# Attention with q and k stored in each dilation's token order, loaded in groups of four tiles, and one software pipeline over pairs of heads

## Time and profile before

| quantity | value |
|---|---|
| time, median of three | 3639.0 us |
| profiled execution: its own time, span | 3632.92 us, 3631.3 us |
| TensorE busy, share of the span | 3100.3 us, 85% |
| projection of q and k: its last PSUM copy begins, next stage's first load | 311.74 us, 318.42 us |
| TensorE busy in 160 to 315 us | 151.71 of 155 us |
| attention: first load issued, first scores, last store issued | 476.43, 489.32, 954.80 us |
| stores of o at dilation 1: two in a row | 607.56, 616.75 us |
| stores of o at the start: third, fourth, fifth, sixth | 532.30, 543.22, 552.41, 561.60 us (second: 515.64) |
| stores of o at dilation 4, one-block tiles | 662.44, 669.77 us |
| TensorE busy, granted clock, 656 to 836 us (dilation 4) | 176.31 of 180 us, 1.00 |
| TensorE busy, granted clock, 836 to 953 us (dilation 16) | 111.83 of 117 us, 1.00 |
| scores matmul, 128 x 256, dilation 1 (520 to 620) and 4 (660 to 780) | 397 ns, 667 ns |
| scores matmul, 128 x 128, dilation 16 (820 to 940) | 423 ns |
| scores weight load, 520 to 620, 660 to 780, 820 to 940 | 195, 317, 307 ns |
| VectorE: scores pass and copy, one block | 289 ns (two a pair), 420 ns |
| ScalarE: exponentials, one block; copy of o | 394 ns (two a pair), 598 ns (one a tile) |
| a store of q or k, issue to landing | 3.8 to 5.6 us |

### The profile page before, as it was taken

One profiled execution on the slowest core, in us unless ns is written; L12 is line 12 of the kernel. 1 busy time (PEld: TensorE's weight loads), 2 busy tenths in 40 slices (PEclk: granted clock), 3 DMA queues, 4 the chain that ended last, 5 costly groups with the idle time before them and its releaser, 6 DMA issues. The chain is left out here.

```text
span 3631.3 us, 55897 instructions
## 1 busy us (share of the span) xinstructions
PE 3100.3 (85%) x14810; PEld 2558.5 (70%) x14811; DVE 1700.1 (47%) x2974; ACT 1391.8 (38%) x2160; POOL 1074.6 (30%) x1242
## 2 busy tenths in 40 slices
PE   7898759999699579966684999999999999999990
PEld 6786548878587457745573888888888878888870
DVE  3111345444576125535643555555456555455436
ACT  2100125435343125522012545555455555455442
POOL 1000010000022001212474444455455554444434
PEclk9999879999899799977797999999999999999995
DMA  3221160201465412233245787887878888778755
GB/s 128 75 71 54 70 220 28 74 22 34 141 192 164 138 48 81 82 125 118 76 122 215 216 237 216 248 243 230 235 233 255 276 246 237 223 226 234 215 133 204
DMA packets 187055, 579.32 MB, mean 160 GB/s; under 512 B 34506, under 2 KB 66130, under 8 KB 159698
## 3 DMA queue, kind: packets, MB, share of 16 engines
q1 hardware_dynamic: 126098, 368.79, 29.1%
q0 software_dynamic: 55216, 186.28, 21.4%
q10 hardware_dynamic: 5648, 23.07, 1.7%
HBM read 425.30 MB, written 152.77 MB: 159 GB/s over the span
## 5 line engine op out<-in xcount | busy, mean ns | idle before, releaser
L101 PE MATMUL exp_gu<-exp_gu_hi,exp_xt_hi 128*128 x1280 | 516.2, 403 | 48.6 <-DVE exp_xt_lo L2227 40.6
L103 PE MATMUL exp_gu<-exp_gu_hi,exp_xt_lo 128*128 x1280 | 502.2, 392 | 0.0
L102 PE MATMUL exp_gu<-exp_gu_lo,exp_xt_hi 128*128 x1280 | 500.1, 391 | 0.0
L2217 DVE TENSOR_TENSOR exp_gu_lo<-exp_raw_gu,exp_gu_hi (+1 forms) x128 | 293.4, 2293 | 287.5 <-ACT exp_gu_hi L2150 285.3
L101 PEld LDWEIGHTS exp_gu<-exp_gu_hi,exp_xt_hi 128*128 128x128 f32 x1280 | 242.0, 189 | 106.7 <-issue 61.3
L2150 ACT ACTIVATE exp_gu_hi<-exp_raw_gu (+1 forms) x128 | 244.7, 1912 | 109.9 <-issue 82.5
L579 PE MATMUL attn_s_ps<-attn_k_t,attn_q_t 128*128 128x256 f32 (+1 forms) x768 | 265.5, 478 | 24.6 <-DMA attn_v_dil<-v 24.6
L103 PEld LDWEIGHTS exp_gu<-exp_gu_hi,exp_xt_lo 128*128 128x128 f32 x1280 | 241.0, 188 | 52.4
L2286 POOL DMA_INDIRECT acc<-exp_out,exp_put_rows x160 | 261.8, 1636 | 49.9 <-issue 45.9
L102 PEld LDWEIGHTS exp_gu<-exp_gu_lo,exp_xt_hi 128*128 128x128 f32 x1280 | 241.6, 189 | 45.7
L101 PE MATMUL exp_y<-exp_dn_hi,exp_ht_hi 128*128 x640 | 264.7, 414 | 5.1 <-DVE exp_ht_lo L2232 5.1
(11 more groups left out here) (335 smaller groups left out, 6433.0 us busy)
## 6 DMA issues: line engine op xcount, KB each, us to landing
exp_raw_gu<-in_exp_gate SPq DMA_DIRECT2D x64, 1024.0 KB, 5.1
exp_raw_gu<-in_exp_up SPq DMA_DIRECT2D x64, 1024.0 KB, 9.4
exp_raw_dn<-in_exp_down SPq DMA_DIRECT2D x64, 1024.0 KB, 10.1
o<-attn_o_sb SPq DMA_DIRECT2D x48, 256.0 KB, 2.1
mix_o_in<-o SPq DMA_DIRECT2D x48, 256.0 KB, 5.7
xv_x_in<-in_x SPq DMA_DIRECT2D x16, 512.0 KB, 3.7
attn_v_dil<-v SPq DMA_DIRECT2D x8, 1024.0 KB, 17.9
mix_x_in<-in_x SPq DMA_DIRECT2D x16, 512.0 KB, 4.4
```

The source lines that it names most:

```text
L101: pe.matmul(out, a_hi, b_hi, start=first, stop=False)
L102: pe.matmul(out, a_hi, b_lo, start=False, stop=False)
L103: return pe.matmul(out, a_lo, b_hi, start=False, stop=last)
L2217: dve.tensor_tensor(by_chunk(gu_lo, s, part), raw_chunk(s, part), f32(by_chunk(gu_hi, s, part)), ALU.subtract).then_inc(gu_cut, 1)
```

```diff
...
-        out = st.sb("out", [P, 2, NG, GRP])
+        out = st.sb("out", [P, 2, len(PATTERNS), T])
...
+                nb = len(PATTERNS)
                 lead(act, out_ready)
-                lead(act, *stored, by=8)
+                lead(act, *stored, by=8 * nb)
                 with act.Fori(0, steps) as i:
                     for u, (scale, dram) in enumerate(((-(HD ** -0.5), qt_dram), (1.0, kt_dram))):
                         t = 2 * i + u
                         act.wait_ge(acc_ready, done(t))
-                        act.wait_ge(stored[u], loaded(i - 1))
-                        act.activation(out[:, u, :, :], acc[:, u, :, :], ACT.Copy, scale=scale).then_inc(out_ready, 1)
+                        act.wait_ge(stored[u], nb * loaded(i - 1))
+                        for b, (_, dil) in enumerate(PATTERNS):
+                            tokens = acc[:, u, :, :].rearrange("p g n -> p (g n)")
+                            last = act.activation(out[:, u, b, :].rearrange("p (n r i) -> p n r i", r=dil, i=P),
+                                                  tokens.rearrange("p (n i r) -> p n r i", r=dil, i=P),
+                                                  ACT.Copy, scale=scale)
+                        last.then_inc(out_ready, 1)
                         act.wait_ge(out_ready, done(t))
-                        act.dma_start(dram[ds(i, 1), :, :].rearrange("a p n -> p (a n)"),
-                                      out[:, u, :, :].rearrange("p g n -> p (g n)")).then_inc(stored[u], 16)
+                        for b in range(nb):
+                            act.dma_start(dram[b][ds(i, 1), :, :].rearrange("a p n -> p (a n)"), out[:, u, b, :])\
+                                .then_inc(stored[u], 16)
                 for u in range(2):
...
     tiles = [(b, dil, m, 1 if m < dil else 2) for b, (_, dil) in enumerate(PATTERNS) for m in range(NT)]
     assert all(window // dil == P for window, dil in PATTERNS)
     branches = len(PATTERNS)
+    J = GRP // P
+    groups = len(tiles) // J
+    total = PAIRS * len(tiles)
+    RING, PROBS, PT = 4, 6, 3
+    LT, LV, LO = 3, 4, 5
     with Stage(nc, "attn") as st:
-        q_t = st.sb("q_t", [P, 2, PAIRS, T])
-        k_t = st.sb("k_t", [P, PAIRS, T])
-        v_dil = st.sb("v_dil", [P, 2, NT, AW])
+        q_t = st.sb("q_t", [P, RING, 2, PAIRS, GRP])
+        k_t = st.sb("k_t", [P, RING, PAIRS, GRP])
+        v_t = st.sb("v_t", [P, RING, J, AW])
         bias = st.sb("bias", [P, 2, HEADS, 2 * P])
         dist_i = st.sb("dist_i", [P, 2 * P], I32)
-        probs = st.sb("probs", [P, 2, HEADS, 2 * P])
+        probs = st.sb("probs", [P, PROBS, 2, 2 * P])
         stats = st.sb("stats", [P, 4, 2, HEADS])
-        p_t = st.sb("p_t", [P, 2, 2, 2, P])
+        p_t = st.sb("p_t", [P, PT, 2, 2, P])
         o_sb = st.sb("o_sb", [P, 2, AW])
         s_ps = st.ps("s_ps", [P, PAIRS, 2, 256])
         pt_ps = st.ps("pt_ps", [P, 2, 2, 256])
         o_ps = st.ps("o_ps", [P, 2, AW])
-        cleared, half_cleared = st.sem("cleared"), st.sem("half_cleared")
-        group_loaded = [st.sem(f"group_loaded{n}") for n in range(NG)]
-        v_loaded = {b: st.sem(f"v_loaded{b}") for b in range(1, branches)}
+        low_cleared, high_cleared = st.sem("low_cleared"), st.sem("high_cleared")
+        group_loaded = [st.sem(f"group_loaded{r}") for r in range(RING)]
...
-        def run(scores, finish, tail=None):
-            for t in range(len(tiles) + 1):
-                for c in range(PAIRS):
-                    if t < len(tiles):
-                        scores(t, c)
-                    if t:
-                        finish(t - 1, c)
-                if t and tail is not None:
-                    tail(t - 1)
-        def tokens(dil, m, count=P, back=0):
-            first = (m // dil) * P * dil + m % dil - back * P * dil
-            return ds(first, count, dil)
+        def tokens(dil, m):
+            return ds((m // dil) * P * dil + m % dil, P, dil)
...
-                pool.memset(q_t[HD:, 0, :, :], 0.0).then_inc(cleared, 1)
-                pool.wait_ge(cleared, 1)
+                for r in range(RING):
+                    pool.memset(q_t[HD:, r, 0, :, :], 0.0).then_inc(low_cleared, 1)
+                pool.wait_ge(low_cleared, RING)
                 for b in range(branches):
...
             def _(pe):
-                def scores(t, c):
-                    b, dil, m, blocks = tiles[t]
-                    if c == 0 and b == 0 and m % (GRP // P) == 0:
-                        pe.wait_ge(group_loaded[m * P // GRP], 64)
-                    if t >= 1:
-                        pe.wait_ge(sm_ready, PAIRS * (t - 1) + c + 1)
+                def keys(t, c):
+                    g, j = divmod(t, J)
+                    return k_t[:, g % RING, c, j * P:(j + 1) * P]
+                def scores(n):
+                    t, c = divmod(n, PAIRS)
+                    g, j = divmod(t, J)
+                    _, dil, _, blocks = tiles[t]
+                    if c == 0 and j == 0:
+                        pe.wait_ge(group_loaded[g % RING], 64 * (g // RING + 1))
+                    if t < J * RING and c == 0 and j == 0:
+                        pe.wait_ge(low_cleared, g + 1)
+                        pe.wait_ge(high_cleared, g + 1)
+                    if n >= PAIRS:
+                        pe.wait_ge(sm_ready, n - PAIRS + 1)
                     for half in range(2):
-                        last = pe.matmul(s_ps[:, c, half, 0:blocks * P], q_t[:, half, c, tokens(dil, m)],
-                                         k_t[:, c, tokens(dil, m, blocks * P, blocks - 1)], start=True, stop=True)
+                        q = q_t[:, g % RING, half, c, j * P:(j + 1) * P]
+                        if blocks == 2 and dil == 1 and j:
+                            last = pe.matmul(s_ps[:, c, half, :], q, k_t[:, g % RING, c, (j - 1) * P:(j + 1) * P],
+                                             start=True, stop=True)
+                        else:
+                            for k in range(blocks):
+                                last = pe.matmul(s_ps[:, c, half, k * P:(k + 1) * P], q,
+                                                 keys(t - dil * (blocks - 1 - k), c), start=True, stop=True)
                     last.then_inc(s_ready, 1)
-                def values(t, c):
-                    b, dil, m, blocks = tiles[t]
-                    pe.wait_ge(pt_copied, PAIRS * t + c + 1)
+                def transposes(n):
+                    t, c = divmod(n, PAIRS)
+                    pe.wait_ge(p_ready, n + 1)
+                    if n >= 2:
+                        pe.wait_ge(pt_copied, n - 1)
+                    for half in range(2):
+                        for k in range(tiles[t][3]):
+                            last = pe.transpose(pt_ps[:, n % 2, half, k * P:(k + 1) * P],
+                                                probs[:, n % PROBS, half, k * P:(k + 1) * P], ident[:, :])
+                    last.then_inc(pt_ready, 1)
+                def values(n):
+                    t, c = divmod(n, PAIRS)
+                    _, dil, _, blocks = tiles[t]
+                    pe.wait_ge(pt_copied, n + 1)
                     if c == 0 and t >= 2:
                         pe.wait_ge(o_copied, t - 1)
-                    if c == 0 and m == 0 and b:
-                        pe.wait_ge(v_loaded[b], 16 * (NT // dil))
                     for half in range(2):
                         h = 2 * c + half
                         for k in range(blocks):
-                            last = pe.matmul(o_ps[:, t % 2, h * HD:(h + 1) * HD], p_t[:, c % 2, half, k, :],
-                                             v_dil[:, b % 2, m - dil * (blocks - 1 - k), h * HD:(h + 1) * HD],
+                            g, j = divmod(t - dil * (blocks - 1 - k), J)
+                            last = pe.matmul(o_ps[:, t % 2, h * HD:(h + 1) * HD], p_t[:, n % PT, half, k, :],
+                                             v_t[:, g % RING, j, h * HD:(h + 1) * HD],
                                              start=k == 0, stop=k == blocks - 1)
                     last.then_inc(pair_done, 1)
...
-                pe.wait_ge(cleared, 1)
-                pe.wait_ge(half_cleared, 1)
-                run(scores, finish, lambda t: values(t, PAIRS - 1))
+                for n in range(total + LV):
+                    if n < total:
+                        scores(n)
+                    if LT <= n < total + LT:
+                        transposes(n - LT)
+                    if LV <= n:
+                        values(n - LV)
...
-                def scores(t, c):
-                    b, dil, m, blocks = tiles[t]
-                    dve.wait_ge(s_ready, PAIRS * t + c + 1)
+                def lowest(n):
+                    t, c = divmod(n, PAIRS)
+                    b, _, m, blocks = tiles[t]
+                    if c == 0 and m == 1 and b + 1 < branches:
+                        slopes(b + 1)
+                    dve.wait_ge(s_ready, n + 1)
```

(124 more changed lines are left out.)

2 lines of the change are left out of this document (removed).

## The result

The changed kernel takes 3546.5 us (median of four runs, 3545.0 to 3549.9) beside 3640.2 us for the kernel before in the same comparison: a ratio of 0.9746, 95% interval 0.9734 to 0.9757, or 94 us less. The profiled execution took 3545.03 us, its span is 3543.4 us.

The account below looks back on a forecast made before the run. The prediction took TensorE to set the pace in attention. Gains of 113 us less 15 us of added costs gave 98 us less, so 3541 us, range 3515 to 3575.

Parts of the forecast that it names:

- Two-block tiles at dilation 4 fall from 13.4 to 9.1 us: Attention at dilation 4: with contiguous q and k reads, 12 tiles fall from 13.4 to 9.1 us, saving 52 us.
- eight 128-column instructions cost what four of 256 did: Scores of a two-block pair at dilation 4: eight 128-column instructions take about 0.9 us, as at dilation 1.
- One-block tiles fall to 4.7 us: Attention: 16 tiles fall from 7.0 us (-37), four at dilation 4 from 7.3 (-10), to 4.7 us a tile.
- The start and the bias and pipeline at dilation 1: Attention: fetching v of dilation 4 no longer holds up the first stores, -9 us; earlier bias and deeper pipeline, -5.
- Two more copies and stores at the projection's end: End of the projection stage: two more copies, 3.8 us, and two more 1 MB stores, about 7, add 11 us.
- The way to a slower kernel that was named: Projection: ScalarE's strided PSUM reads cost ten times contiguous, eight steps grow 25 us each, about 3740 us; chance slower 0.03.
- Group loads ahead of stores in short tiles: Attention, short tiles: group loads issued ahead of stores add 4 us.

## Why the prediction was right, and what it mis-sized

The forecast was 98 us less, at 3541 us; measured were 94 us less, at 3546.5 us.

**The main cause is the contiguous reads of q and k in the scores matmuls.** With the new layout alone, in the old order of work, the kernel took 3552.1 us, 86 us less than before; with the new order of work alone, all reads as before, it took 3618.3 us, 20 us less. With the whole change but one operand read at every fourth column, k or q, it took 3642.4 and 3640.8 us, as long as before the change; both keep the ring of slots, the loads and the new order, so these do not carry the gain without the contiguous reads. By the timeline of TensorE a 128-column score instruction (a float32 matmul is two of them) comes every 0.12 us with contiguous operands and every 0.23 to 0.24 us with either one strided.

The Trainium skill, "Advanced Engine Details and Errata", section "Memory Cachelines", says that SBUF is read in lines of 16 bytes and that at least two hits on a line are needed to hide the access time. Every fourth float32 is one hit a line, and the trace agrees that this costs time: with k at every fourth column 0.94 us for eight instructions became 1.84 us. No run here read at a stride of two or three, so the size of a line and the two hits are not tested.

Point by point:

- *Two-block tiles at dilation 4 fall from 13.4 to 9.1 us, 52 us in all.* Right. They take 8.89 us, 12 x 4.55 = 55 us less. That eight 128-column instructions cost what four of 256 did was argued from the transposes' pace; it held, 0.94 against 0.92 us a pair. One step of the working is off: the rows give 0.92 + 0.43 + 0.84 = 2.19 us a pair, so four pairs are 8.8 us and not the 9.2 of a tile at dilation 1. The missing 0.4 us lies between tiles of the old order, where TensorE waits for VectorE's copy of the last pair (0.20 us at 605.80) and then runs two products in a row; the new order takes it out, and tiles come at 8.79 us at dilation 1 and 8.89 at dilation 4.
- *One-block tiles fall to 4.7 us, 47 us for 20 of them.* Right in kind and slightly too small where nothing waits: 4.45 us a tile, 16 x 2.59 + 4 x 2.88 = 53 us. TensorE was the limit, at 1.1 us a pair. Not all of this is the reads: with the new layout in the old order a one-block tile took 5.30 us and a two-block one at dilation 4 9.30 us, so by the tile times some 86 of the 108 us of these two points come with the layout and some 22 with the order.
- *The start and the bias and pipeline at dilation 1: 9 + 5 us.* From the first load of attention to the sixth store of an output tile it is 85.2 us before (476.43 to 561.60) and 76.2 after (486.67 to 562.90), 9 less; ten further tiles at 8.79 instead of 9.19 us give 4. Right in sum, 13 us, but not in its parts: the first stores are still held up. TensorE's longest wait behind them fell from 11.3 to 2.5 us, and with the layout alone this stretch took 72.5 us, so the new order gave 3.8 us of it back.
- *Two more copies and stores at the projection's end: 11 us lost.* Measured 8.75 us: 3.8 for the copies as forecast, and 5.0 for the stores instead of 7. The copies take 1.88 us each, strided PSUM reads or not, against 1.89 before. The way to a slower kernel that was named, strided PSUM reads ten times as slow, did not come: all 24 copies lie between 1867 and 1893 ns. (Its price was too high as well: two copies at ten times 1.88 us and one more are 39.5 us, 20 and not 25 above the step of 19 us, which makes about 3700 us and not 3740.) The pooling stage behind it took 1.5 us more (159.5 against 158.0). The change does not explain most of that: with the order of work alone, where nothing ahead of attention was changed, the pooling stage took 159.3 us.
- *Group loads ahead of stores in short tiles: 4 us lost.* This term was mis-sized: it cost 18.5 us. The figure comes from a comparison with the changed kernel given four output tiles instead of two and eight tiles of statistics instead of four: after the group loads issued at the ends of tiles 16, 32 and 36, the intervals between stores exceed those of that kernel by 6.6, 6.5 and 5.4 us, 18.5 us together. The mechanism was the one named, a store queued behind 3 MB of loads with only two output tiles and four of statistics to bridge it; VectorE waited up to 4.7 us at a time. What was left out is that TensorE stops with it and comes back at a lower clock: it idled from 792.64 to 796.50 us, its granted clock fell from 1.00 to 0.50 in that time and was 1.00 again from 802 us on, so that a second interval is long too (6.76 us instead of 4.45). With four output tiles and eight of statistics the kernel took 3522.7 us, 24 us less than the changed kernel; a fourth wait at the start of attention, worth 4.4 us by the same comparison, went with them.

The sum nearly closes: -55 - 53 - 13 + 18.5 = -102.5 us in attention, where the trace shows -104.5, with 2 us at the changes from one kind of tile to the next not assigned; with +8.75 for the projection and +1.5 for the pooling stage it is -94. That the forecast came within 4 us of the measured gain owes something to luck: the tiles gained 9 us more than forecast, the group loads cost 14.5 us more.

The two parts alone saved 86 and 20 us, 106 together, and 94 in one kernel. The difference lies where the tiles outrun the stores. On top of the new layout the new order saves 0.86 us in each of 20 one-block tiles and 0.4 us in each of some 22 two-block tiles, 26 us; but it pays the 18.5 us behind group loads, which the old order with its tiles of 5.3 us does not pay, and 3.8 us at the start. That leaves 4 us; the two attention stages differ by 5.6 us (382.7 against 377.1). With more store buffers the whole change saves 118 us, more than the two parts alone. The layout in the old order was not run with more buffers.

The Trainium skill, "DMA: Bandwidth & Descriptors", section "Queues, rings and completion order", says that SyncE's DMAs share one row of rings and that each DMA engine takes its descriptors in ring order. The trace agrees: a store of 8 KB of statistics lands in 2.2 us at the median, but one issued at 785.35 us, behind 3 MB of loads, landed after 10.1 us, within 1 us of the last of these loads (issued at 784.26 us, landed after 10.3). Whether order in the ring holds it back, or only that all DMA engines are busy with the loads, is not separated, since no run put the stores on another queue.

## What to carry to other kernels

When an operand of a float32 matmul is read with a stride, compare its start-to-start time with that of a contiguous matmul of the same size, and remember that making one side contiguous may give nothing while the other stays strided. Where several orders of the same data are needed, let the engine with time to spare write each order once, and price the last copies and stores, which nothing hid here (8.75 us). When a change shortens the steps of a pipeline, size its output buffers anew, from the time that a store behind the longest load takes to land (10.4 us here) and the new step (4.45 us). Four output tiles and eight of statistics were enough here; fewer were not tried, nor which of the two was needed.

## What the hardware showed that was not expected

- A stride of four elements on the weights costs as much as one on the moving operand in 128-column float32 matmuls (12.77 and 12.53 us a tile against 8.89), and both together hardly more (6.5 us a one-block tile with a stride of 16 on both, against 6.39 and 6.24, contiguous 4.45).
- A wait of 4.5 us on VectorE cost 6.5 us. TensorE idled from 792.64 to 796.50 us, its granted clock was 0.50 in 795 to 796 us, and in 798 to 804.3 us, busy throughout, it had a mean of 0.71.
- ScalarE reads PSUM at strides of 4 and 16 elements at the speed of contiguous reads: 24 copies of 128 x 2048 in 1867 to 1893 ns.
